# The C halo moved into the first main pass, an earlier start of the main passes, and tile-by-tile waits for two kinds of projection

## The diff under test

The unit "ch" leaves pass 3 and goes into pass 4, just ahead of each C projection, whose weights it shares; it reads hlast, a copy of the last four columns of hT(3) that ScalarE makes in pass 3 (unit "hk"). ScalarE multiplies the result by the flag as it takes it out of PSUM (unit "cx"); VectorE's flag multiplication keeps only the x and B part. The main passes start at beat 97 instead of 99 (the prefix ends at beat 96). And the first projections b0, b1 and o of a pass wait for each of their 16 input tiles ahead of the matmul that reads it, where the whole projection waited for the last tile before.

```diff
 def pass_start(p):
-    return 24.0 * p if p < 4 else 99.0 + 176.0 * (p - 4)
+    return 24.0 * p if p < 4 else 97.0 + 176.0 * (p - 4)
...
-        if p == 3:
-            pl.put(t + 2.9, "ch", p, g)
...
+    if p == 3:
+        pl.put(b + 2.0, "hk")
...
         conv_block(pl, t + 4, p, "C", g, t + 6.2)
+        if p == 4:
+            pl.put(t + 3.95, "ch", p, g)
+            pl.put(t + 4.95, "cx", p, g)
...
-    elif _u[0] == "ch":
-        WEIGHTS.append((_u[1], "C", _u[2]))
...
+        hlast = sb("hlast", [128, 16, 4], BF16)
...
-                    if n in ("b0", "b1"):
-                        if i == 0:
-                            e.wait_ge(*(at("ga", p, 15) if n == "b0" else at("yo", p, 7, 1)))
...
+                    ready = None
+                    if n == "b0":
+                        rhs, ready = [yT[:, kc, :] for kc in range(16)], [("ga", p, kc) for kc in range(16)]
+                    elif n == "b1":
+                        rhs = [yT[:, 16 + kc, :] for kc in range(16)]
+                        ready = [("yo", p, kc // 2, kc % 2) for kc in range(16)]
                     elif n == "o":
-                        if i == 0:
-                            e.wait_ge(*at("mg", p, 15))
-                        rhs = [mg[:, kc, :] for kc in range(16)]
+                        rhs, ready = [mg[:, kc, :] for kc in range(16)], [("mg", p, kc) for kc in range(16)]
...
+                    for kc in range(16):
+                        if ready and i == 0:
+                            e.wait_ge(*at(*ready[kc]))
+                        m = e.matmul(pb(b), lhsT=wv[:, kc, :], rhs=rhs[kc], start=(kc == 0), stop=(kc == 15))
+                    m.then_inc(*on("pj", p, n, i))
...
                     b = bank(u)
+                    e.wait_ge(*at("hk"))
                     for kc in range(15):
-                        e.matmul(pb(b, 0, 4), lhsT=wv[:, kc, :], rhs=hT(p)[:, kc, 508:512], start=(kc == 0), stop=False)
+                        e.matmul(pb(b, 0, 4), lhsT=wv[:, kc, :], rhs=hlast[:, kc, :], start=(kc == 0), stop=False)
...
                         if p == 4:
-                            e.wait_ge(*at("halof"))
+                            e.wait_ge(*(at("hoc", p, i) if n == "C" else at("halof")))
...
+                elif k == "hk":
+                    e.wait_ge(*at("hT", 3, 15))
+                    e.copy(out=hlast[:], in_=hT(3)[:, :, 508:512]).then_inc(*on("hk"))
+                elif k == "cx":
                     _, p, g = u
                     e.wait_ge(*at("ch", p, g))
-                    e.copy(out=halo[:, 24 + g, :], in_=pb(BANK[u], 1, 4)).then_inc(*on("hoc", p, g))
+                    e.wait_ge(*at("halof"))
+                    e.activation(out=halo[:, 24 + g, :], in_=pb(BANK[("ch", p, g)], 1, 4), func=AF.Identity,
+                                 scale=cols[:, C_FLAG:C_FLAG + 1]).then_inc(*on("hoc", p, g))
...
                     e.wait_ge(*at("ho", 3, "B", 7))
-                    e.wait_ge(*at("hoc", 3, 7))
-                    e.tensor_scalar(out=halo[:].rearrange("p g n -> p (g n)"), in0=halo[:].rearrange("p g n -> p (g n)"),
+                    xb = halo[:, 0:24, :].rearrange("p g n -> p (g n)")
+                    e.tensor_scalar(out=xb, in0=xb,
```

More of the change, by code:

```diff
@@ L258, in weight_given_back @@
         return ("vv", p, i // 4, 3)
-    return ("ch", p, i) if name == "C" and not is_main(p) else ("pj", p, name, i)
+    return ("pj", p, name, i)
 def bank_given_back(u):
@@ L290, in released_by @@
         return ("hc", a[0], a[1], 2 * a[2] + 1 if is_main(a[0]) else 0)
-    return ({"pj": "ev", "vv": "v1", "mx": "mk", "cb": "cm", "sg": "re", "yn": "ye", "ac": "at", "tr": "tv"}.get(k, k),) + a
+    return ({"pj": "ev", "vv": "v1", "mx": "mk", "cb": "cm", "sg": "re", "yn": "ye", "ac": "at", "tr": "tv", "ch": "cx"}.get(k, k),) + a
 LATE = {"tr": 0.9, "st": 0.7, "sg": 0.3, "vv": 0.4, "mx": 0.4}
@@ L613, in tensor @@
                     b = bank(u)
-                    if n in ("b0", "b1"):
-                        if i == 0:
-                            e.wait_ge(*(at("ga", p, 15) if n == "b0" else at("yo", p, 7, 1)))
-                        base = 16 if n == "b1" else 0
-                        rhs = [yT[:, base + kc, :] for kc in range(16)]
+                    ready = None
[4 more added lines that the diff above has]
+                        ready = [("yo", p, kc // 2, kc % 2) for kc in range(16)]
                     elif n == "o":
-                        if i == 0:
-                            e.wait_ge(*at("mg", p, 15))
-                        rhs = [mg[:, kc, :] for kc in range(16)]
+                        rhs, ready = [mg[:, kc, :] for kc in range(16)], [("mg", p, kc) for kc in range(16)]
                     else:
                         rhs = [hT(p)[:, kc, :] for kc in range(16)]
[L625 to L631, removed]
+                        if n == "x":
+                            ready = [("hT", p, kc) for kc in range(16)]
+                    for kc in range(16):
[3 more added lines that the diff above has]
+                    m.then_inc(*on("pj", p, n, i))
                 elif k == "ch":
@@ L635, in tensor @@
                     b = bank(u)
+                    e.wait_ge(*at("hk"))
                     for kc in range(15):
-                        e.matmul(pb(b, 0, 4), lhsT=wv[:, kc, :], rhs=hT(p)[:, kc, 508:512], start=(kc == 0), stop=False)
-                    e.matmul(pb(b, 0, 4), lhsT=wv[:, 15, :], rhs=hT(p)[:, 15, 508:512], start=False, stop=True).then_inc(
+                        e.matmul(pb(b, 0, 4), lhsT=wv[:, kc, :], rhs=hlast[:, kc, :], start=(kc == 0), stop=False)
+                    e.matmul(pb(b, 0, 4), lhsT=wv[:, 15, :], rhs=hlast[:, 15, :], start=False, stop=True).then_inc(
                         *on("ch", p, g))
@@ L911, in scalar @@
                             *on("fsq", p, i))
-                elif k == "ch":
+                elif k == "hk":
+                    e.wait_ge(*at("hT", 3, 15))
+                    e.copy(out=hlast[:], in_=hT(3)[:, :, 508:512]).then_inc(*on("hk"))
+                elif k == "cx":
                     _, p, g = u
                     e.wait_ge(*at("ch", p, g))
-                    e.copy(out=halo[:, 24 + g, :], in_=pb(BANK[u], 1, 4)).then_inc(*on("hoc", p, g))
+                    e.wait_ge(*at("halof"))
+                    e.activation(out=halo[:, 24 + g, :], in_=pb(BANK[("ch", p, g)], 1, 4), func=AF.Identity,
+                                 scale=cols[:, C_FLAG:C_FLAG + 1]).then_inc(*on("hoc", p, g))
                 elif k == "si":
@@ L1001, in scalar @@
                     if j == 0 and c == 0:
-                        e.wait_ge(*(at("pj", p - 1, "o", 15) if p > 4 else at("ch", 3, 7)))
+                        e.wait_ge(*(at("pj", p - 1, "o", 15) if p > 4 else at("pj", 3, "B", 7)))
                     e.copy(out=vn[:, c, j * 512:(j + 1) * 512], in_=pb(BANK[("vv", p, j, c)])).then_inc(*on("v1", p, j, c))
```

## The program it belongs to

```python
h = rms_norm(x, norm_w[l])
proj = h  w_in[l]                               # (b, s, IN_PROJ_DIM)
y_a = gmlp_spatial_gating(u, v, z_a, ...)        # 128-position chunks
# branch B: causal depthwise conv of 4 taps on xBC, SiLU, chunked SSD scan
xbc = jax.nn.silu(causal_depthwise_conv(xbc, conv_w, conv_b))
y_b = ...
branches = jnp.stack([y_a, y_b], axis=2)
branch_d = jnp.einsum('bsne,ned->bsnd', branches, w_branch[l])
gates = jax.nn.sigmoid(gate_logits + b_gate[l])
merged = jnp.sum(gates * branch_d, axis=2)
x = x + merged  w_out[l]
return rms_norm(x, final_norm_w)
```

## The kernel as it stood

| | |
|---|---|
| median time | 3189.47 us (3188.37 to 3648.56, 3 runs) |
| the profiled execution's own time | 3187.36 us |
| its span, slowest core | 3185.8 us |
| TensorE matmuls busy | 3030.3 us (95%) |
| VectorE busy | 1651.5 us (52%) |
| ScalarE busy | 1295.9 us (41%) |
| stretch 425 to 450 us: TensorE / VectorE busy, DMA share | 24.82 / 23.36 us, 1.03 |
| stretch 450 to 475 us: TensorE / VectorE busy, DMA share | 15.16 / 22.23 us, 0.84 |
| stretch 475 to 500 us: TensorE / VectorE busy, DMA share | 24.60 / 13.44 us, 0.52 |

### Its profile

The page is one execution under the profiler, slowest core; times in us unless marked ns, Lnnn a source line. Parts: engine busy times, 40 slices in busy tenths (PEclk is TensorE's granted clock), DMA queues, the critical chain, the costliest instruction groups (busy, mean ns, idle before and its releaser), DMA issues.

```text
span 3185.8 us, 49997 instructions; the slowest of 8 cores (3177.6 to 3185.8 us)
## 1 busy us (share of the span) xinstructions
PE 3030.3 (95%) x15832; PEld 1445.7 (45%) x16142; DVE 1651.5 (52%) x2605; ACT 1295.9 (41%) x2722; POOL 445.9 (14%) x836
## 2 busy tenths in 40 slices
PE   6999989999999989999999989999999999999997
PEld 2444445444444444444444444444444444444443
DVE  3877886666622356666321556665223566662114
ACT  4576655555411135555211245554111355551011
POOL 2111111111111101111111101111111111111111
PEclk9999999999999999999999999999999999999999
DMA  9988996878899988788999978778999888788996
GB/s 209 173 149 157 182 155 120 139 128 132 140 183 183 173 174 146 123 138 133 168 184 171 177 159 145 125 132 143 185 181 173 171 143 141 131 131 147 160 173 145
DMA packets 154191, 495.38 MB, mean 155 GB/s; under 512 B 17232, under 2 KB 17488, under 8 KB 153936
## 3 DMA queue, kind: packets, MB, share of 16 engines
q0 software_dynamic: 116496, 423.81, 79.1%
q1 hardware_dynamic: 37440, 68.35, 7.9%
HBM read 899.07 MB, written 16.78 MB: 287 GB/s over the span
## 4 chain that ended last, share of the span: by engine, by line
PE 62%; DVE 18%; issue 8%; ACT 7%; DMA 3%; SPq 1%; DVEq 1%; ACTq 0%
PE ps L628 51%; DVE sb_cacc L1154 6%; PE ps L647 4%; PE ps L631 3%; DMA sb_ybuf<-x_all 2%; DMA out<-sb_yac 1%; ACT sb_dec L962 1%; DVE sb_scT L1246 1%; DVE sb_xdec L1184 1%; ACT sb_dec L977 1%; ACT sb_cacc L877 1%; DVE sb_ybuf L1277 1%; DVE sb_yac L1260 1%; ACT L995 1%; DVE sb_hT L1035 1%
## 5 line engine op out<-in xcount | busy, mean ns | idle before, releaser
L628 PE MATMUL ps<-sb_hT,sb_ring 128*128 128x512 bf16 x7254 | 1683.4, 382 | 22.7 <-DVE sb_cbs L1228 7.7
L628 PEld LDWEIGHTS ps<-sb_hT,sb_ring 128*128 128x128 bf16 x7440 | 723.9, 98 | 869.4 <-issue 44.0
L542 POOL DMA_DIRECT2D sb_ring<-wn x808 | 429.3, 533 | 2683.6 <-PE ps L631 2322.4
L1154 DVE SCALAR_TENSOR_TENSOR sb_cacc<-sb_xpre,sb_cols,sb_cacc 128x512 f32<-128x512 f32 x672 | 503.0, 750 | 303.0 <-ACT sb_cacc L877 253.1
L628 PE MATMUL ps<-sb_ybuf,sb_ring 128*128 128x512 bf16 x1887 | 433.2, 379 | 2.4 <-DVE sb_ybuf L1277 0.7
L1131 DVE TENSOR_TENSOR sb_dec<-sb_dec,ps 128x512 f32<-128x512 f32 x128 | 88.1, 688 | 597.8 <-PE ps L631 597.8
L628 PE MATMUL ps<-sb_vm,sb_ring 128*128 128x512 bf16 x1638 | 380.9, 382 | 10.1 <-DVE sb_vm L1137 7.2
L894 ACT ACTIVATE sb_dec<-ps,sb_cols 128x512 f32<-128x512 f32 x128 | 88.0, 687 | 690.4 <-PE ps L631 690.3
L628 PEld LDWEIGHTS ps<-sb_ybuf,sb_ring 128*128 128x128 bf16 x1920 | 187.6, 98 | 228.1 <-issue 2.5
L628 PEld LDWEIGHTS ps<-sb_vm,sb_ring 128*128 128x128 bf16 x1680 | 163.8, 98 | 202.9 <-issue 15.3
L647 PE MATMUL ps<-sb_ring,sb_hT 128*128 128x512 bf16 x992 | 233.9, 386 | 12.9 <-DVE sb_cbs L1228 5.9
(11 more groups left out here) (204 smaller groups left out, 2510.8 us busy)
## 6 DMA issues: line engine op xcount, KB each, us to landing
sb_ring<-wn POOLq DMA_DIRECT2D x808, 512.0 KB, 8.3
sb_ybuf<-x_all SPq DMA_DIRECT2D x80, 256.0 KB, 16.0
sb_xt<-x_all SPq DMA_DIRECT2D x24, 256.0 KB, 8.6
out<-sb_e SPq DMA_DIRECT2D x24, 256.0 KB, 3.5
out<-sb_yac SPq DMA_DIRECT2D x24, 256.0 KB, 2.6
sb_gz<-x_all SPq DMA_DIRECT2D x16, 256.0 KB, 9.3
sb_cacc<-x_all SPq DMA_DIRECT2D x12, 256.0 KB, 5.8
sb_xpre<-x_all SPq DMA_DIRECT2D x9, 256.0 KB, 8.5
```

The costliest lines, as they stand in the source:

```text
L542: e.dma_start(out=ring[:, i % NSLOT, :], in_=wn[block_of(name, n)]).then_inc(*on("w%d" % (i % NSLOT), WEIGHTS[i], by=16))
L628: e.matmul(pb(b), lhsT=wv[:, kc, :], rhs=rhs[kc], start=(kc == 0), stop=False)
L1154: e.scalar_tensor_tensor(out=cacc[:, m % NCA, :], in0=xpre[:, m % NCV, t:t + 512], scalar=cols[:, C_CW + 32 * t + ci:C_CW + 32 * t + ci + ...
```

## Measured

The kernel now needs 0.56% less time.

The changed kernel takes 3172.24 us (median of 17 runs, 3170.7 to 3185.68); the kernel before, run beside it, 3190.06 us. The ratio is 0.9944, 95% interval 0.9933 to 0.9955: 17.9 us less (14.4 to 21.4). The measured time lies inside the forecast range of 3166 to 3184 us. In six of the 17 runs of the kernel before, one die or both ran at a lower granted clock and took 3281 to 3733 us; every ratio here leaves such runs out.

A forecast was written before the change was run, and what follows sets the result against it. The prediction took TensorE to bound the kernel, busy 3030.3 of 3185.8 us. Its terms summed as 3189.5 - 7.7 (early start and halo) - 7 (waits) = 3174.8 us; it predicted 3174.5 us, range 3166 to 3184.

The forecast's parts named there:

- 2.3 us of net cost for the halo: C halo moved from prefix to main pass: 3.3 us paid there, about 1 us returned by the prefix.
- TensorE bounds the kernel: Whole kernel: TensorE is busy 3030.3 of 3185.8 us, so a change pays only where it waits or its work shrinks.
- the eight weight loads: Prefix pass 3: the eight weight loads saved by moving the halo were not waited for, so no gain from them.
- The hole where prefix and main pass meet: Seventh group's states wait 9.30 us for xdec; starting two beats earlier fills this and ends the slow stretch: 10 us.
- The slow clock behind the hole: First x projection after the xdec wait runs at half pace; filling the wait saves another 1.5 to 2 us.
- The halo costs 3.3 us in the main pass: C halo's 16 narrow matmuls, 0.41 us, move into a pass TensorE limits: 3.3 us for eight.
- Out of the prefix it was to return about 1 us: Halo matmuls taken out of the prefix return only about 1 us, as VectorE sets the pace in its second half.
- The net of early start and halo: Boundary of prefix and main passes: 10 - 3.3 + 1 = 7.7 us saved.
- The tile-by-tile waits: First output projection's last-tile waits in four passes, 7.2 us, covered by fifteen matmuls; 0.7 us at branch projections; 7 us saved.
- The way to slower: At the boundary, x results wait for the flagged halo, blocking PSUM banks; 9.3 us stays, halo and waits cost: 3193 us.

## Looking back

### Why the prediction was right

The main cause of the 17.9 us is the earlier start of the main passes: that line alone, in the kernel before, made it 11.8 us faster (ratio 0.9963, 0.9950 to 0.9976). The tile-by-tile waits alone made it 7.7 us faster (0.9976, 0.9965 to 0.9987). The halo's move alone did not make it faster: 2.6 us slower by the ratio, 1.0008, and its interval (0.9997 to 1.0018) includes no change. The forecast was 15 us less, added up from 10 us for the start, 2.3 us of net cost for the halo and 7 us for the waits; each part measured alone has its forecast sign and about its size, the halo's move within the noise.

- **TensorE bounds the kernel, so look where it stands.** Right. It was busy 95% of the span. The two waits that the change takes away came back as time almost in full, and the eight weight loads taken out of pass 3 brought nothing of their own: no wait for weights is among those of TensorE before, though the DMA share read 1.03 there, and with the early start alone, at a share of 1.02, the hole fills all the same.
- **The hole where prefix and main pass meet, put at 10 us.** Right: 9.3 us of TensorE's wait for VectorE's xdec, which the state matmuls read, fell to about 1 us, and the projection behind it left half clock. With the early start alone the first main pass closes 9.75 us sooner. The mechanism is the order of work. VectorE's chain of convolution taps is no faster (the states of two neighbouring groups stay 11 us apart); TensorE got 8.5 us of ready work (two x projections and the dt matmuls) ahead of the instruction that waits for it. The slow clock behind the hole was put at 1.5 to 2 us and cost 1.6 to 2.4 from core to core (5.85 to 6.58 against 4.22 us for the same eleven pieces of work).
- **The halo costs 3.3 us in the main pass.** Right for that pass: 16 narrow matmuls still take 0.41 us, eight times. Out of the prefix it was to return about 1 us, and it returned 1.6, half of what its matmuls take there (8 times 0.41 us). The reason is the one that was given, with the border a little off: from the dt matmuls of pass 3 to the states of its fourth group TensorE sets the pace, and each step from group to group gets shorter by 0.36 to 0.41 us, 2.0 us together; the next step gains 0.3 us, and the one after it is 0.65 us longer than before, because VectorE sets the pace by then and TensorE only waits longer for xdec. Where the halo alone was moved, the first main pass closed 1.5 us later. What the forecast has no term for: with the halo moved and the old waits, the three main passes behind it took 3 to 4 us more than without the move (2043.6 against 2039.8 us on average over the cores, and 2042.8 against 2039.7 with the early start in both). The cause is open, and the whole change does not show it (2034.8 us, where the tile-by-tile waits alone have 2036.2).
- **The net of early start and halo, put at 7.7 us.** Right in size: 7.0 us by the ratio (3.5 to 10.5), 9.2 us by the marks of the first main pass. The early start without the halo's move took 4 us less than both together (3177.77 against 3182.07 us), so the halo's move is a cost that the forecast rightly set against the start's gain, at 2.3 us.
- **The tile-by-tile waits, put at 7 us.** Right: 7.7 us. Four waits of 1.8 us ahead of the first output projection are gone from the trace, and its fifteen earlier matmuls cover VectorE's last multiplication and addition. That later stages give none of this back is shown for most of it only: TensorE's other waits in the main passes vary by 4 us between the cores of one run, so a return of 1 or 2 us would not be seen.
- **The way to slower** supposed that x results which wait for the flagged halo would block the PSUM banks. That did not occur: in the changed kernel, behind the wait of 1.19 us the next projection starts at 465.76 us and the rows show no wait for a bank.

### What to carry to other kernels

When one engine's queue stands on a result of a slower engine, look for independent work that is ready by then and comes just behind it in the same queue; moving it ahead took no added work here and gave 11.8 us. Moving work out of a stage pays only for the part of that stage in which its engine sets the pace (1.6 of 3.3 us here), and it has to be paid where it lands if that engine is the limit there: price both ends, and measure the move alone before it is kept. Where a long accumulation starts on the last of many inputs, wait for each input at the instruction that reads it.

### What the runs showed of the hardware that was not expected

The same wait of TensorE can cost its clock or not. In prefix pass 3 of the kernel before, TensorE stands 2.35 us on cores 2 and 5 alike before the transposes of the last group of pass 2, which come a little into pass 3. Their stretches of 5 us around that wait, core 2:

```profile
370.00:375.00 5.00, 2.63 (x41) 2.07 (x43) 3.29 (x5) 4.97 (x12) 0.53 (x1) 0.63 1.04 226
375.00:380.00 5.00, 5.00 (x22) 2.08 (x21) 4.31 (x12) 2.66 (x9) 0.00 (x0) 0.69 0.81 141
```

and core 5:

```profile
365.00:370.00 5.00, 2.38 (x45) 1.77 (x46) 3.38 (x6) 4.97 (x11) 0.53 (x1) 1.00 1.04 242
370.00:375.00 5.00, 5.00 (x30) 2.41 (x28) 4.14 (x10) 4.92 (x16) 1.05 (x2) 1.00 1.02 186
```

On core 2 the granted clock falls (0.63 on average in the first stretch) and the next 15 matmuls of 128x512 take 5.44 us; core 5 stays at 1.00 and needs 3.40. That moves everything behind by 2.6 us (from the dt matmuls of pass 3 to the states of the last group of pass 2 it is 27.8 or 25.2 us). In the profile of before five of eight cores had at least 27.7, in that of after five had the short time, 24.8 (it is 0.4 us less than 25.2 because one halo unit is gone from it). Whoever compares one core of each could take up to 2.6 us of this for an effect of the change; the marks above are therefore those of cores that did not fall. The Trainium skill says of its own measurements in "TensorE: Matmul & The Clock Gate", section "What's actually happening", that the number of matmuls at the slow clock when a kernel starts varies from run to run of one kernel; here a fall in the middle of the kernel varies between cores of one run.
